# Moving the embedding gain and bias on GpSimd from inside the first attention loop to between the weight splits ahead of it

## What was changed

The gain and bias of the rows of chunk 0 become eight full-width instructions (128x1024), a multiply and an add for each block. `emb_gains` becomes a generator, and one of the eight is issued behind each of the eight weight splits `("u",1,0)` to `("wo",0,0,1)` ahead of `head_masks(0)`; the last add stands behind the last split. The pieces inside the attention loop go away. The semaphore `emb_rows` now counts blocks, one each, so its thresholds change. `head_masks` waits on the product `("po",1,3)`, the pooling product of the last group, where it waited on `("q",1,3)`. In the order of the products of chunk 1 these stand at the end: `... u3 po1 q3 po2 po3`.

```diff
--- before.py
+++ after.py
@@ -133,7 +133,6 @@
 
 
 LAST_STEP = 32 + 5
-LAST_UNIT = ("q", 1, 3)
 
 
 def layer(nc, x, emb_ln_g, emb_ln_b, rel_bias, w_in, pool_w, pool_scale, kv_norm_g, w_uk, w_uv, w_o,
@@ -524,7 +523,7 @@
 
             def store_stage(b):
 
-                sp.wait_ge(emb_rows, 4 * CB + b + 1)
+                sp.wait_ge(emb_rows, CB + b + 1)
                 sp.dma_start(spilld[CB + b], emb_stage[:, b % 2, :]).then_inc(spilled, 16)
 
             def load_mlp_unit(c, g, j):
@@ -595,7 +594,7 @@
             for b in range(CB):
                 sp.dma_start(rows[:, b, :], spilld[b]).then_inc(rows_in, 16)
             load_units(units[U[("iq", 1, 3)]:U[("wo", 0, 1, 0)]])
-            sp.wait_ge(emb_rows, 4 * CB)
+            sp.wait_ge(emb_rows, CB)
             load_gains(ln1_g, ln1_b)
             load_units(units[U[("wo", 0, 1, 0)]:U[("mlp", 0, 0)]])
             load_mlp(0)
@@ -810,7 +809,7 @@
             def head_masks(c):
 
 
-                pool.wait_ge(g_full, EV[LAST_UNIT])
+                pool.wait_ge(g_full, EV[("po", 1, 3)])
                 for v in range(2):
                     for k in (CB * c + 1, CB * c + 3):
                         for tiles in (probs_hi, probs_lo):
@@ -830,22 +829,17 @@
                                        near_bias[:, h, NEAR - near:NEAR], ALU.add).then_inc(mask_full, 1)
                     if m % 4 == 3 and m - 7 >= 32 * c:
                         spread_reciprocals((m - 7) // 4)
-                    if c == 0:
-                        emb_gains(m)
                 spread_reciprocals(8 * c + 7)
 
-            def emb_gains(m):
-
-                b, part = divmod(m, 8)
-                at = slice(part % 4 * 2 * P, part % 4 * 2 * P + 2 * P)
-                if part == 0:
-                    pool.wait_ge(gains_in, 32)
+            def emb_gains():
+
+                pool.wait_ge(gains_in, 32)
+                for b in range(CB):
                     pool.wait_ge(rows_in, 16 * (b + 1))
-                piece = rows[:, b, at]
-                if part < 4:
-                    link(pool.tensor_tensor(piece, piece, gains[:, 0, at], ALU.mult))
-                else:
-                    pool.tensor_tensor(piece, piece, gains[:, 1, at], ALU.add).then_inc(emb_rows, 1)
+                    link(pool.tensor_tensor(rows[:, b, :], rows[:, b, :], gains[:, 0, :], ALU.mult))
+                    yield b
+                    pool.tensor_tensor(rows[:, b, :], rows[:, b, :], gains[:, 1, :], ALU.add).then_inc(emb_rows, 1)
+                    yield b
 
             def staged_gains(b):
 
@@ -892,7 +886,10 @@
 
             pool.wait_ge(*LO[("iq", 1, 1)])
             keys_queries_lo(pool, 1, link, ahead)
-            lo(*units[U[("iq", 1, 3)] + 3:U[("wo", 0, 0, 2)]])
+            gained = emb_gains()
+            for name in units[U[("iq", 1, 3)] + 3:U[("wo", 0, 0, 2)]]:
+                lo(name)
+                next(gained)
             head_masks(0)
             lo(*units[U[("wo", 0, 0, 2)]:U[("mlp", 0, 0)]])
             lo(("mlp", 0, 0), ("mlp", 0, 1))
@@ -1166,7 +1163,7 @@
 
 
                 dve.wait_ge(rows_in, 16 * CB * (c + 1))
-                dve.wait_ge(emb_rows, 4 * CB + CB * c)
+                dve.wait_ge(emb_rows, CB * (c + 1))
                 for nh, u, b in projection_steps():
                     n = 8 * c + 4 * nh + b
                     if u == 3:
```

## The program it belongs to

```python
x = layer_norm(x, emb_ln_g, emb_ln_b)          # (x - mean) * rstd * g + b
proj = x @ w_in                                 # pool channels, queries, latent, indexer
pool_out = einsum(multiscale_pool(u), pool_w) * pool_scale
o_lat = dsa_sparse_attention(...)               # top-256 keys, softmax with a T5 bias
mix = concatenate([pool_out, attn_out]) @ w_o
x = layer_norm(ALPHA * x + mix, ln1_g, ln1_b)   # the residual needs x with g and b in it
ff = square(relu(x @ w_up)) @ w_down
x = layer_norm(ALPHA * x + ff, ln2_g, ln2_b)
```

## Where the time went without the edit

| | before |
|---|---|
| time, median of 3 (lowest to highest) | 1253.87 us (1251.68 to 1254.1) |
| the profiled execution, its time and its span | 1251.68 us, 1249.9 us |
| TensorE busy | 1192.2 us (95%) |
| VectorE busy | 852.5 us (68%) |
| ScalarE busy | 540.0 us (43%) |
| GpSimd busy | 518.3 us (41%) |
| chain that ended last | PE 79%, POOL 9%, DVE 6% |
| busy tenths of POOL in slices 6 to 9 (187 to 312 us) | 4 9 4 5 |

### One profiled run, no edit

How to read it: one execution, slowest core, us unless ns; L and a number is a source line. 1 busy time by engine, 2 the same in 40 slices (tenths; PEclk the granted TensorE clock), 3 DMA queues, 4 the chain that set the end, 5 groups by cost and what they waited for, 6 DMA issues and landing times.

```text
span 1249.9 us, 16263 instructions
## 1 busy us (share of the span) xinstructions
PE 1192.2 (95%) x5551; PEld 959.6 (77%) x5551; DVE 852.5 (68%) x1291; ACT 540.0 (43%) x875; POOL 518.3 (41%) x420
## 2 busy tenths in 40 slices
PE   5999999789999999999999989979899999999997
PEld 4776686568788778778788778968788888888886
DVE  6388986887857888888988878857533333333357
ACT  4545633665165244244244266642342442433440
POOL 2235764945335676776775653222002102103002
PEclk9999999999999999999999999999999999999999
DMA  7723431021314333242243300044233332323331
GB/s 224 251 77 100 154 89 64 1 68 34 102 35 135 96 107 118 84 127 92 86 132 100 97 5 1 2 146 123 77 92 100 103 101 88 115 97 88 118 101 68
DMA packets 126852, 118.63 MB, mean 95 GB/s; under 512 B 5773, under 2 KB 99530, under 8 KB 126794
## 3 DMA queue, kind: packets, MB, share of 16 engines
q1 hardware_dynamic: 126794, 117.86, 30.4%
HBM read 107.34 MB, written 10.50 MB: 94 GB/s over the span
## 4 chain that ended last, share of the span: by engine, by line
PE 79%; POOL 9%; DVE 6%; issue 3%; ACT 2%; DMA 1%; POOLq 0%; DVEq 0%; SPq 0%; ACTq 0%
PE g_bank L1644 15%; PE g_bank L1646 15%; PE g_bank L1645 15%; PE wide L1644 8%; PE wide L1646 8%; PE wide L1645 8%; POOL wlo L454 3%; PE g_bank L1802 3%; PE g_bank L1604 2%; POOL rows L864 1%; PE wide L1708 1%; PE wide L1709 1%; POOL mask L829 1%; DVE logit L1063 1%; POOL emb_stage L856 1%
## 5 line engine op out<-in xcount | busy, mean ns | idle before, releaser
L454 POOL TENSOR_TENSOR wlo<-wring,whi 128x1024 fp32r<-128x1024 f32 (+1 forms) x94 | 229.5, 2442 | 221.4 <-ACT whi L1508 123.4
L1644 PE MATMUL g_bank<-xhi,whi 128*128 128x512 f32 (+2 forms) x768 | 301.5, 393 | 4.8 <-DVE xlo L695 3.8
L1646 PE MATMUL g_bank<-xhi,wlo 128*128 128x512 f32 (+2 forms) x768 | 297.6, 387 | 0.0
L1645 PE MATMUL g_bank<-xlo,whi 128*128 128x512 f32 (+2 forms) x768 | 297.5, 387 | 0.0
L1508 ACT ACTIVATE whi<-wring 128x1024 fp32r<-128x1024 f32 x120 | 127.1, 1059 | 355.9 <-PE wide L1646 179.8
L454 DVE TENSOR_TENSOR wlo<-wring,whi 128x1024 fp32r<-128x1024 f32 (+1 forms) x66 | 84.4, 1278 | 197.8 <-ACT whi L1508 192.7
L1644 PE MATMUL wide<-whi,hhi 128*128 128x512 f32 x480 | 190.2, 396 | 0.8 <-POOL wlo L454 0.8
L1646 PE MATMUL wide<-whi,hlo 128*128 128x512 f32 x480 | 189.6, 395 | 0.0
L1645 PE MATMUL wide<-wlo,hhi 128*128 128x512 f32 x480 | 189.6, 395 | 0.0
L1644 PEld LDWEIGHTS g_bank<-xhi,whi 128*128 128x128 f32 (+1 forms) x768 | 144.6, 188 | 39.9 <-DVE xlo L695 4.3
L1645 PEld LDWEIGHTS g_bank<-xlo,whi 128*128 128x128 f32 (+1 forms) x768 | 144.7, 188 | 32.9 <-issue 1.8
(11 more groups left out here) (238 smaller groups left out, 1931.7 us busy)
## 6 DMA issues: line engine op xcount, KB each, us to landing
wring<-in_w_up SPq DMA_DIRECT2D x64, 512.0 KB, 4.1
wring<-in_w_down SPq DMA_DIRECT2D x64, 512.0 KB, 3.7
wring<-in_w_in SPq DMA_DIRECT2D x26, 512.0 KB, 3.7
wring<-in_w_o SPq DMA_DIRECT2D x16, 512.0 KB, 4.0
rows<-in_x SPq DMA_DIRECT2D x8, 512.0 KB, 5.0
normalized_rows<-rows SPq DMA_DIRECT2D x8, 512.0 KB, 6.7
rows<-normalized_rows SPq DMA_DIRECT2D x4, 512.0 KB, 5.0
emb_stage<-normalized_rows SPq DMA_DIRECT2D x4, 512.0 KB, 4.9
```

Source lines behind the costliest of these rows:

```text
L454: eng.tensor_tensor(parts_of(name, lo_tile(name)), parts_of(name, wring[n % 4]), parts_of(name, hi_tile(name)).bitcast(F32), ALU.subtract) ...
L1644: nc.tensor.matmul(out_ap, w_hi, m_hi, start=first, stop=False)
L1645: nc.tensor.matmul(out_ap, w_hi, m_lo, start=False, stop=False)
L1646: return nc.tensor.matmul(out_ap, w_lo, m_hi, start=False, stop=last)
```

## A guess before measuring

It took GpSimd, nearly full with VectorE close behind, to bound the first half of chunk 0's attention, and TensorE from 250 us. Losing 2.1 and regaining 2.2 us sums to about zero: 1253.9 us, range 1250.8 to 1257.0.

## On the chip

Change in run time: +0.81%.

The changed kernel takes 1262.38 us (median of 4, 1261.06 to 1264.2) where the kernel before takes 1252.78 us over the runs beside it. The ratio is 1.0081, with a 95% interval of 1.0064 to 1.0096: slower by 0.8%, and outside the range that was given. (The eight splits that now have an instruction behind them are those of `("q",1,2)`, `("u",1,0)` to `("u",1,3)`, `("q",1,3)`, `("wo",0,0,0)` and `("wo",0,0,1)`; the text on the change named the first of them wrongly.)

The account below looks back on a forecast made before the run.

Parts of the forecast that it names:

- 2.1 us lost at the start of the first attention: Start of chunk 0's attention: about 2.4 us later, less some given back by the values made meanwhile, counted as 2.1 us lost.
- Seven of the eight fit into idle time: GpSimd ahead of the attention: seven full-width instructions, estimated at 2.4 us, fit the about 4 us idle before each split.
- The later copies are held, about 1.6 us: Pooling's last group: later copies held about 1.6 us, product and masks' wait near 215 us, still before the masks.
- The attention starts about 2.4 us late, for the masks wait behind the eighth instruction: Before the attention: the eighth instruction follows the split ending at 215.2 us, delaying clearing and first mask about 2.4 us.
- The loop gives 2.2 us back: Attention loop: 32 pieces, some 24 us, leave GpSimd, but VectorE then sets the pace, so 2.2 us back.
- strongest way to the other side: Loop keeps its pace, set by VectorE's chain with TensorE; late start and held copies stay whole: 1256.8 us; slower given 0.20.

## Looking back

### Why the prediction was wrong

The prediction gave no change, as the sum of 2.1 us lost at the start of the first attention and 2.2 us won inside it. The kernel became slower by 0.8%, and the main cause is neither of those two terms. It is that GpSimd's moved instructions and VectorE's pooling arithmetic (copies of a few columns, adds of a tile to itself, and a combining instruction, in four groups) run at the same time and hold each other up: one waits until the instruction of the other is over. The pooling's 24 instructions took 31.9 us and not 18.8, and the last pooled group reached TensorE 8.3 us later. With four multiplies of the same size put beside the pooling of the kernel before, and nothing taken out of the attention loop, the kernel was 8 us slower; with the moved arithmetic left out of the changed kernel it was 1.7 us faster than before.

**"Seven of the eight fit into idle time."** This step failed. In GpSimd's own row they fit: it idled 3 to 4 us before each split and they take 2.4 to 2.9 us. But that idle time was also the time in which VectorE worked undisturbed. The adds of the pooling had all lain in it, and the last instruction of the pooling slipped in 0.4 us ahead of a split.

**"The later copies are held, about 1.6 us."** The prediction saw one held instruction, a 128x16 copy that took 2.00 us until the split beside it ended, and took it for a matter of copies, with an end near 215 us that the later start would hide. It was the right row, read too narrowly: the held pooling cost 8.3 us and ended so late (221.85 us) that it hid the eighth instruction. Adds with two SBUF inputs were held as well, 2.5 to 2.9 us where they take 0.71, and the combining instruction too, 2.78 us and not 0.69. In the pooling of before they never met a GpSimd instruction, but the same trace has such a case elsewhere, and it could have been read there: an add with two SBUF inputs, 128x640, took 3.00 us beside a split, while one of 128x1024 with no GpSimd instruction beside it took 1.23 us. VectorE, then GpSimd:

```profile
451.11 3.00 DVE L998 TENSOR_TENSOR score<-work,score 128x640 f32<-128x640 f32 x1
...
713.58 1.23 DVE L998 TENSOR_TENSOR score<-work,score 128x1024 f32<-128x1024 f32 x1
```

```profile
451.04 2.39 POOL L454 TENSOR_TENSOR wlo<-wring,whi 128x1024 fp32r<-128x1024 f32 x1
```

The Trainium skill states the rule in SBUF — State Buffer, section "SBUF: two separate sides": the pair of ports that VectorE shares with GpSimd is an exclusive lock held for a whole instruction, taken by any GpSimd instruction and by a VectorE one that runs in a two-port mode or has two SBUF inputs, the last only against a GpSimd one that reads SBUF. The runs agree where they test it; in which mode the copies run, no trace shows. Beside a multiply the adds took 2.5 to 2.9 us; beside a memset, which reads nothing, 0.71 us; copies were held by the memset too, 3.02 us and not 2.00; and the search for the top keys, whose instructions read one tensor, kept its 0.69 us beside GpSimd's add at 180.4 to 182.8 us. It works the other way as well: a GpSimd multiply that came second took 2.87 us and not 2.40.

**"The attention starts about 2.4 us late, for the masks wait behind the eighth instruction."** This step failed too. GpSimd was idle for 4.6 us ahead of its clearing, and with the masks' wait put back as it was the kernel took the same 1262.4 us. The start was set by the last pooling product, which stands ahead of the logits in TensorE's order. The eighth instruction did have a part, as one more that held the pooling: a copy beside it took 2.19 us. With only four multiplies and no eighth instruction that copy took 0.17 us, but the first masks and pieces of the loop met the end of the pooling and cost it 1.0 us, and the product was 7.3 us late and not 8.3.

**No term for TensorE's clock.** While TensorE waited 7.09 us for the last pooled group the granted clock fell to 0.50, 1.2 GHz, and the 12 products behind it that make the attention's values took 5.3 us and not 3.0. With 60 transposes put into that gap the clock stayed at 1.00, the value products took 3.0 us, and the profiled span was 3.4 us shorter. The medians of the runs differ by 1.2 us only, with overlapping intervals, so the mean price of the clock is not settled. The Trainium skill, TensorE: Matmul & The Clock Gate, section "What's actually happening", has the same two levels, and the trace agrees. In the changed kernel's trace the delay of 8.3 us had so become 11.7 us by the second logit of the attention.

**"The loop gives 2.2 us back."** Right in kind and a little large. From the second logit to the output projection the kernel takes 54.57 us before and 53.09 us after, 1.5 us less, though 24 us of GpSimd's work left the loop. Something else sets the pace there, as forecast: in the changed kernel VectorE is the fullest engine, with 8.5 of 10 us from 235 to 245 us, but no run shows it alone as the limit. Less would have done: with only 12 of the 32 pieces taken out, beside the key search, the stretch took 53.10 us, and the kernel was at 0.998 (0.9963 to 0.9998) of before.

The "strongest way to the other side" named 1256.8 us, by a loop that keeps its pace. (No sum is given for it: 2.4 and 1.6 us on 1253.9 make 1257.9.) The loop did not keep its pace. The direction came true by another way and 5.6 us further.

### What to carry to other kernels

Idle time of GpSimd is not free time if VectorE works in it: before moving GpSimd work, list what VectorE runs in the new place, and count each copy and each instruction with two SBUF inputs as waiting out the GpSimd instruction beside it. Here instructions of one size (three of them) cost nothing beside a search with one-input instructions and 8 us (four of them) beside a pooling by adds. An instruction that is oddly long for its shape (16 columns in 2.00 us) was a held one here, and is a reason to ask which others of that engine would be held if they met the same neighbour; and where the held engine feeds TensorE, add what the clock loses in the gap.

### What the runs showed of the hardware that was not expected

- A VectorE add of 128x527 with two SBUF inputs took 0.71 us alone and beside a GpSimd memset, and up to 2.87 us beside a GpSimd multiply or add with SBUF inputs.
- A VectorE copy of 128x16 or less took 0.15 to 0.17 us alone, and 2 to 3 us when it met full-width GpSimd instructions. A memset was enough to hold it: 3.02 us and not 2.00. A 128x512 tensor-by-scalar instruction at the end of the key search was held too, 2.53 us and not 0.43, at no cost, as VectorE had to wait for its next data anyway.
- The wait is written into the instruction's length in the profile, so VectorE's busy time grew by 14.7 us with the same 1291 instructions.
- After 7.09 us of waiting the granted clock was 0.50 and the pooling product took 2.07 us, where it took 1.12 us both before and with the gap filled.
